# Issuing the ada_w transfers from ScalarE instead of the sync engine in a four-layer GLA and neighbourhood-attention backbone

### What is the reference?

```python
def adaln(cond, w, b):
    m = jax.nn.silu(cond) @ w + b
    return jnp.split(m, 3, axis=-1)

for i in range(DEPTH):                       # DEPTH = 4
    sh_l, sc_l, gt_l = adaln(cond_lat, ada_w[i], ada_b[i])
    sh_c, sc_c, gt_c = adaln(cond_ctx, ada_w[i], ada_b[i])
    h_lat = x * (1 + sc_l) + sh_l
    h_ctx = ctx * (1 + sc_c) + sh_c
    if i % N_MIXERS == 0:
        y_lat, y_ctx = gla_layer(h_lat, h_ctx, ...)
    else:
        y_lat, y_ctx = na_layer(h_lat, h_ctx, ...)
    x = layer_norm(ALPHA * x + gt_l * y_lat, ln_g[i], ln_b[i])
    if need_ctx:
        ctx = layer_norm(ALPHA * ctx + gt_c * y_ctx, ln_g[i], ln_b[i])
```

### What was edited?

From group 9 on, the transfer of the next group's columns is issued by ScalarE, right behind its copy of the rows of the group before, and no longer by the sync engine. The condition is the same one, that TensorE has finished with the buffer; ScalarE has waited for it already for its copy. Transfers from another engine go through another queue, and they count on a semaphore of their own. Group 8 stays on the sync engine.

```diff
+    ada_sem = lambda g: 4 if g > 8 else ada_slot(g)
...
-    d_ada = [sig("d_ada%d" % i) for i in range(4)]
+    d_ada = [sig("d_ada%d" % i) for i in range(5)]
...
         def ada_rows(g, pa):
-            pe.wait_ge(d_ada[ada_slot(g)], g)
+            pe.wait_ge(d_ada[ada_sem(g)], g)
...
     def scalar_engine(e):
         act = Eng(e)

+        def ada(g):
+            if g < len(ada_groups):
+                act.wait_ge(p_ra, g - 1)
+                e.dma_start(out=ada_buf(g), in_=ada_src(g)).then_inc(*d_ada[ada_sem(g)](g, by=16))
+
...
                 for u in its[i]:
                     if u[0] == "ra":
                         ada_rows(u[1], ps[bank[u]])
+                        ada(u[1] + 1)
...
             elif kind == "ra":
                 ada_rows(unit[1], ps_u)
+                ada(unit[1] + 1)
...
     def sync_engine(e):
         sp = Eng(e)

-        def ada(g):
-            if g < len(ada_groups):
-                sp.wait_ge(p_ra, g - 1)
-                e.dma_start(out=ada_buf(g), in_=ada_src(g)).then_inc(*d_ada[ada_slot(g)](g, by=16))
-
...
-                for u in its[i]:
-                    if u[0] == "ra":
-                        ada(u[1] + 1)
...
-                    for unit in extra.get(n, []):
-                        if unit[0] == "ra":
-                            ada(unit[1] + 1)
...
-        ada(8)
+        sp.wait_ge(p_ra, 7)
+        e.dma_start(out=ada_buf(8), in_=ada_src(8)).then_inc(*d_ada[ada_sem(8)](8, by=16))
```

More of the change, by code:

```diff
@@ L1031, in scalar_engine @@
             if g in (1, 3):
-                e.dma_start(out=ada_buf(g + 4), in_=ada_src(g + 4)).then_inc(*d_ada[ada_slot(g + 4)](g + 4, by=16))
+                e.dma_start(out=ada_buf(g + 4), in_=ada_src(g + 4)).then_inc(*d_ada[ada_sem(g + 4)](g + 4, by=16))
         for t in range(1, 11, 2):
```

### What did one profiled run look like?

One profiled execution on the slowest core, in us unless ns is written; L12 is line 12 of the kernel. 1 busy time (PEld: TensorE's weight loads), 2 busy tenths in 40 slices (PEclk: granted clock), 3 DMA queues, 4 the chain that ended last, 5 costly groups with the idle time before them and its releaser, 6 DMA issues.

```text
span 2882.9 us, 64385 instructions; the slowest of 8 cores (2842.6 to 2882.9 us)
## 1 busy us (share of the span) xinstructions
PE 2207.3 (77%) x21328; PEld 1570.0 (54%) x21328; DVE 1751.5 (61%) x3864; ACT 1554.9 (54%) x3302; POOL 1182.8 (41%) x943
## 2 busy tenths in 40 slices
PE   3767787777688888897575777778776998898764
PEld 2545665644466665666343555656544666666631
DVE  0445545568267766677491455555783777777757
ACT  0545666756255555565363466667562565665622
POOL 1135555669222222210294455556691222222039
PEclk9988988989789999997797888888988999999777
DMA  9443332244575666543465422323346666555344
GB/s 226 143 88 74 67 74 67 64 118 164 105 120 92 113 95 111 107 80 56 111 185 117 98 68 67 82 59 80 112 161 116 115 88 87 87 87 87 54 124 169
DMA packets 442372, 296.70 MB, mean 103 GB/s; under 512 B 329216, under 2 KB 395072, under 8 KB 442048
## 3 DMA queue, kind: packets, MB, share of 16 engines
q1 hardware_dynamic: 328352, 247.78, 35.1%
q0 software_dynamic: 108672, 37.96, 12.1%
q10 hardware_dynamic: 5024, 6.85, 0.8%
HBM read 219.32 MB, written 36.70 MB: 89 GB/s over the span
## 4 chain that ended last, share of the span: by engine, by line
PE 39%; POOL 16%; issue 14%; DMA 13%; DVE 11%; ACT 6%; DVEq 1%; SPq 0%; POOLq 0%; ACTq 0%
PE psum L665 8%; PE psum L657 6%; POOL arena L1520 6%; DMA arena<-arena 5%; PE psum L559 4%; PE psum L751 4%; PE psum L579 3%; DVE t L1267 3%; POOL arena L1522 3%; PE psum L724 2%; POOL xt L1392 2%; PE psum L737 2%; DVE t L1262 2%; POOL arena L1443 2%; DVE arena L1194 2%
## 5 line engine op out<-in xcount | busy, mean ns | idle before, releaser
L983 ACT ACTIVATE arena<-t,nm 128x832 bf16<-128x832 f32 (+1 forms) x544 | 512.6, 942 | 389.6 <-DVE nm L1262 190.6
L1480 POOL TENSOR_TENSOR arena<-arena 128x512 bf16<-128x512 f32 (+1 forms) x72 | 86.8, 1205 | 1001.9 <-DVE arena L1239 987.2
L1262 DVE CUSTOM_DVE_ANT_0 t<-psum,arena 128x832 f32<-128x832 f32 x416 | 391.1, 975 | 84.2 <-PE psum L724 78.0
L657 PE MATMUL psum<-hT,arena 128*128 128x512 bf16 (+1 forms) x1216 | 279.6, 379 | 40.5 <-DMA arena<-na_w_in 38.0
L665 PE MATMUL psum<-arena,hT 128*128 128x128 bf16 x4480 | 304.8, 232 | 2.1 <-ACT UT L941 1.9
L779 PE MATMUL psum<-arena,UT 128*128 128x512 bf16 x1120 | 260.1, 392 | 57.4 <-DMA arena<-w_out 38.0
L665 PEld LDWEIGHTS psum<-arena,hT 128*128 128x128 bf16 x4480 | 281.0, 105 | 18.6 <-issue 11.9
L566 PE MATMUL psum<-arena,hT 128*128 128x256 bf16 x2304 | 270.2, 274 | 1.6 <-DMA arena<-gla_w_in 1.4
L751 PE MATMUL psum<-arena 128*128 128x64 bf16 (+1 forms) x3520 | 223.4, 202 | 46.8 <-DMA arena<-arena 46.8
L566 PEld LDWEIGHTS psum<-arena,hT 128*128 128x128 bf16 x2304 | 226.4, 98 | 29.0 <-issue 2.0
L1520 POOL TENSOR_TENSOR arena<-arena,lnb 128x1024 f32<-128x1024 f32 x70 | 196.4, 2805 | 95.3 <-ACT arena L1020 95.2
(11 more groups left out here) (135 smaller groups left out, 4261.9 us busy)
## 6 DMA issues: line engine op xcount, KB each, us to landing
adaW<-ada_w SPq DMA_DIRECT2D x42, 1024.0 KB, 6.1
xs<-arena SPq DMA_DIRECT2D x54, 512.0 KB, 2.9
arena<-natab SPq DMA_DIRECT2D x32, 640.0 KB, 6.0
xt<-xs SPq DMA_DIRECT2D x35, 512.0 KB, 4.3
lnb<-rope SPq DMA_DIRECT2D x32, 512.0 KB, 5.6
xt<-xt SPq DMA_DIRECT2D x128, 128.0 KB, 2.4
arena<-na_w_in POOLq DMA_DIRECT2D x64, 256.0 KB, 6.1
arena<-xin SPq DMA_DIRECT2D x18, 512.0 KB, 7.0
```

Source lines behind the costliest of these rows:

```text
L657: ins = e.matmul(ps_u[:, 0:n], lhsT=Wp[:, 4 * (p % 2) + w, k, :], rhs=hT[:, k, a:a + n], start=k == 0, stop=k == KC - 1)
L983: e.activation(out=E[:, 2 * hp + (n + 1) % 2, 0:cols], in_=Sx[:, hp, 0:cols], func=AF.Exp, scale=-1.0, bias=nm[:, (n + 1) % T, hp:hp + 1], ...
L1262: e.tensor_tensor_reduce(out=Sx[:, hp, c0:c0 + m], in0=S[hp][:, c0:c0 + m], in1=tab[:, 2 * (p % 2) + hp, tc:tc + m], scale=1.0, scalar=3.0 ...
```

### How fast was the old version?

| | |
|---|---|
| time, median of 3 runs | 2877.88 us (2873.41 to 2878.93) |
| profiled execution | 2884.43 us, span of its slowest core 2882.9 us |
| spans of the 8 cores | 2842.6 to 2882.9 us |
| TensorE matmuls busy | 2207.3 us (77%) |
| VectorE busy | 1751.5 us (61%) |
| ScalarE busy | 1554.9 us (54%) |
| GpSimd busy | 1182.8 us (41%) |
| queue q1, which holds the sync engine's transfers | 247.78 MB, 35.1% of 16 engines |
| chain that ended last | TensorE 39%, GpSimd 16%, issue 14%, DMA 13%, VectorE 11%, ScalarE 6% |

### What was predicted before the run?

In attention, a chain through ScalarE's exponentials, transposes and TensorE, delayed by ada_w transfers, was taken as the path; 20 + 5 - 10 = 15 us off 2877.9 gives 2863 us, range 2838 to 2886.

### What happened to the run time?

Run time went down by 1.0%.

The kernel became faster: the ratio of its times to those of the kernel before is 0.990 (95% interval 0.987 to 0.993), some 28 us of 2877.9. Its undisturbed runs took 2846.86 and 2849.61 us; executions in which half of the chip ran at a lower clock are left out on both sides. The profiled execution took 2849.61 us, and its slowest core spans 2848.1 us.

The account below looks back on a forecast made before the run.

Parts of the forecast that it names:

- 20 in attention: Attention layers: 15 transfers, each giving back 1.3 us of about 3 us lost behind the 1 MB; 20 us gained.
- 5 in GLA: GLA layers: 24 transfers leave the queue shared with the swaps of the rotary halves; 5 us gained.
- 10 for ScalarE's issues: ScalarE pays 39 issues of about 0.38 us, 15 us; about 10 us lie on the chain, since its exponentials feed it.
- the place behind the 1 MB in one queue: Attention: the change removes the transpose's place behind the ada_w transfer in the sync engine's queue; some 2 us back each.
- The loss to competition from the other queue: Attention: the 1 MB still competes from another queue; up to 0.7 us lost per transfer for tiles meeting its rest.
- the 3 us: Attention: each of 15 transposes behind the 1 MB costs about 3 us in a chain TensorE waits out, 45 us together.
- 0.5 us of wait and issue: Attention: sync engine's wait for the ada_w product and issue of 1 MB before the transpose, removed by the change; about 0.5 us.

### Why the forecast had the right direction and half the size

The forecast was 2863 us, 15 us less (20 in attention and 5 in GLA, less 10 for ScalarE's issues); about 28 us came. By stages, as means of the cores, the attention layers gave 41.7 us and the GLA layers lost 11.0. The time lies in the range of 2838 to 2886, but two terms were mis-sized and one had the wrong sign. That the sum came this near is in part luck: attention gave 22 us more than forecast and ScalarE's issues cost some 9 us less, and GLA, 16 us worse, hid about half of that.

**The main cause.** The gain comes from attention, and there from the order in which the sync engine runs its program. Before, it waited for TensorE's product with `ada_w`, issued the next 1 MB of `ada_w` and only then the next tile's transpose. The transpose landed 6.0 us later, and ScalarE and TensorE stood idle for it, 4.67 and 4.20 us in this case of layer 1 before the change (ACT is ScalarE, PE is TensorE; the wait stands in brackets):

```profile
1009.97 0.51 ACT L983 ACTIVATE arena<-t,nm 128x256 bf16<-128x256 f32 x1 [4.67 <-DMA arena<-arena]
1010.02 0.80 PE L751 MATMUL psum<-arena 128*128 128x64 bf16 x12 [4.20 <-DMA arena<-arena]
```

Without that wait the transpose mostly starts 1.3 to 1.6 us ahead of the 1 MB and lands in 2.9 us (median over the eight cores; 2.8 to 7.7). The forecast held that what goes away is the place behind the 1 MB in one queue; it is the place behind it in the program's order, and the queue does not matter. Two runs part this from the queue. With everything in the old queue and the 1 MB merely put behind the next transpose, layer 1 took 631.5 us against 666.7, the full gain. With the 1 MB in ScalarE's queue and the transpose still held until its rows were copied, layer 1 took 673.0 us and the transpose 5.95 us, and the kernel was no faster than before (ratio 1.001).

**The loss to competition from the other queue (20 us forecast in attention, 41.7 measured).** The forecast gave each of 15 transfers 2 us back for the transpose that now starts ahead and took off up to 0.7 us for the later ones that meet the transfer's rest, which left 1.3 us; 2.8 us came back, nearly the 3 us that it had put down as the cost. The competition is as real as the forecast said: started 0.5 us behind the 1 MB, a transpose loses 3 us whichever queue the 1 MB is in. What the forecast undersized was the lead. It counted 0.5 us of wait and issue, but the transpose needs no more than ScalarE's exponentials, which were done before the product in the case shown: there it leads by 1.6 us and lands in 2.9 us, so all of the 3 us comes back and not 2. The later ones still lose: over the eight cores, two thirds of the next transposes start 2 to 4 us behind the 1 MB and take 3.6 us (median), and one third start 1 to 2 us behind and take 4.8 us. But little of that is waited for: from 2 us before each transfer of layer 1 to 12 us behind it, TensorE's waits for transposes fell from 31.3 to 12.0 us and ScalarE's from 45.3 to 11.8 us (sums over the layer's twelve transfers, means of the cores). So the competition stays, but the transpose ahead escapes it. The Trainium skill, page "DMA: Bandwidth & Descriptors", section "Issuing engines are not separate DMA queues", says that transfers from ScalarE, the sync engine and GpSimd run on the same 16 DMA engines and interleave; the 5.95 us in two queues beside 6.04 us in one agree. The same section says that issuing from several engines saves only the sequencer's issue time, usually small. Here an issue took 0.38 us, and a transfer moved was worth 2.8 us, since the issuing engine's in-order wait moved with it.

**The clock.** A part of the 2.8 us goes with TensorE's clock. Layer 1 of core 1 (stretch, its us, busy us of each engine, granted clock, DMA share, GB/s), first before, then after, then with another queue but the old order:

```profile
743.30:1411.50 668.20, 545.96 (x6801) 398.86 (x6802) 434.99 (x1132) 360.59 (x749) 118.15 (x81) 0.89 0.57 97
```

```profile
743.20:1377.80 634.60, 538.95 (x6801) 393.00 (x6802) 435.31 (x1132) 361.12 (x749) 118.87 (x82) 0.91 0.62 102
```

```profile
738.30:1413.60 675.30, 549.91 (x6800) 402.46 (x6801) 435.30 (x1132) 360.54 (x749) 118.16 (x81) 0.88 0.57 96
```

Of the 33.6 us that core 1 gained, TensorE's busy time gives 7.0 us, for the same 6801 matmuls at a granted clock of 0.91 instead of 0.89 (means over its two levels, 1.2 and 2.4 GHz); the other 26.6 us are idle time. In the case above TensorE stood idle from 1005.8 to 1010.0 us and again from 1014.1 to 1016.4 us, and the lower level was granted from 1007.0 to 1013.8 us and from 1017.2 to 1020.6 us, so that the 20 us from 1002 to 1022 us have a mean of 0.74. How much of the 7.0 us lies on the path is not shown.

**ScalarE's issue (10 us forecast on the path).** The page after puts ScalarE's issues at 0% of the chain; in the mean of the eight cores they hold 0.3, 0.1, 0.7 and 0.0 us of it in layers 0 to 3. At one transfer of layer 1 the issue of 0.38 us starts 0.02 us after the copy of the rows does, at 1026.72 and 1026.70: ScalarE's sequencer, which issues transfers, does so while the engine copies. And the next exponential there waits 1.29 us for VectorE anyway. The forecast took 10 us for what costs about 1.

**GLA (5 us of gain forecast, 11 us of loss measured).** The forecast looked at the queue and not at when ScalarE comes to the issue. In the first two steps of a GLA layer ScalarE copies the rows 4 to 7 us after the product is ready, and now the transfer leaves with it. Timeline of core 1, layer 2, before: the transfer 0.1 us behind the product, the copy and the four swaps of the rotary halves long after it.

```profile
1588.92 1.07 PE L481 MATMUL psum<-adaW,ccp 128*32 128x256 f32 x16
...
1590.11 0.38 SPq L1538 DMA_DIRECT2D adaW<-ada_w  x1
...
1595.51 0.36 ACT L819 ACTIVATE rows<-psum 128x256 f32<-128x256 f32 x1
...
1596.49 2.35 SPq L1567 DMA_DIRECT2D xt<-xt  x4
```

After, the same place; the last line shows what VectorE (DVE) waited for then:

```profile
1537.17 1.07 PE L482 MATMUL psum<-adaW,ccp 128*32 128x256 f32 x16
...
1543.75 0.37 ACTq L819 DMA_DIRECT2D adaW<-ada_w  x1
...
1544.01 0.36 ACT L825 ACTIVATE rows<-psum 128x256 f32<-128x256 f32 x1
...
1545.01 2.90 SPq L1570 DMA_DIRECT2D xt<-xt  x4
...
1553.26 1.07 PE L482 MATMUL psum<-adaW,ccp 128*32 128x256 f32 x16 [0.45 <-DMA adaW<-ada_w]
...
1553.86 0.69 DVE L1209 TENSOR_TENSOR xt<-xt,lnb 128x512 f32<-128x512 f32 x1 [4.50 <-DMA xt<-xt]
```

The 1 MB leaves 5.5 us after the product and 1.3 us ahead of the swaps, which VectorE then awaits for 4.5 us. In the chain of layer 2 the swaps hold 22.2 us after the change against 15.5 before (means of the cores), about the layer's loss. The swaps' times to landing there, before and after:

```profile
DMA to landing us min/median/max: 2.2/2.3/2.4
```

```profile
DMA to landing us min/median/max: 5.6/6.8/8.2
```

With the first two transfers of each GLA layer back on the sync engine, layer 2 took 506.8 us instead of 512.6, against 506.0 before the change. That settles layer 2. Layer 0 stayed at 511.6 us in that run; its 4.4 us of loss are not explained, and it took 505.9 to 510.2 us in four traces with GLA's transfers on the sync engine, so a part may be scatter. Leaving all of GLA on the sync engine gave a ratio of 0.985 to the kernel before.

### What carries over to other kernels?

When a large transfer delays a small urgent one, look first at the program order of the engine that issues both, and at what it waits for ahead of the urgent one: in these attention layers putting the 1 MB behind the next transpose in the same queue gave all that another engine's queue gave, and another queue with the old order gave nothing. An engine that takes over an issue also sets its time: ask how far that engine runs behind the signal at each place, and what small transfer follows it there. The cost of the issue itself can vanish behind an instruction that the engine is executing: here 39 issues of 0.38 us held about 1 us of the chain.

### What did the hardware show that was not expected?

A DMA transpose that starts 0.5 us behind a 1 MB load takes as long when the load comes from another queue (5.95 us) as when it stands ahead in its own queue (6.04 us); over the eight cores the median is 6.2 us in both. Transposes that start over 4 us ahead of such a load take 2.9 us (median). One that started 1.6 us ahead, and so overlapped the load by 1.3 us, lost nothing that the landing shows (2.9 us).
